# One GpSimd power in place of eight or more VectorE instructions per reciprocal root

### Which function is being tuned?

```python
def rmsnorm(x, g):
    y = x * lax.rsqrt(jnp.mean(x * x, axis=-1, keepdims=True) + EPS)
    return y * g
def layernorm_nogain(xf):
    xc = xf - jnp.mean(xf, axis=-1, keepdims=True)
    return xc * lax.rsqrt(jnp.mean(xc * xc, axis=-1, keepdims=True) + EPS)
...
h = rmsnorm(x, g_mix[i]); z = h @ w_in[i]
q, k, v, g, u, sv = jnp.split(z, cuts, axis=-1)
r = chunk_retention(rotary(q), rotary(k) * 128 ** -0.5, v)
y_ret = silu(g) * layernorm_nogain(r) * ret_norm_g[i]
y_sg = spatial_gating(gelu(u), gelu(sv), w_s[i], b_s[i], sg_norm_g[i])  # normalises sv
x = x + concat([y_ret, y_sg]) @ w_out[i]
x = x + square(relu(rmsnorm(x, g_ffn[i]) @ w_ff1[i])) @ w_ff2[i]
x = x + sigmoid(rmsnorm(x, g_ple[i]) @ w_ple_gate[i]) * (p[i] @ w_ple[i])
return rmsnorm(x, g_final)
```

### What was edited?

The function `rsqrt` took 0.5 (v + eps) and made 1/sqrt(v + eps) of it by an integer shift, an integer subtraction from a constant and three Newton steps, all on VectorE: 8 instructions for one column, 11 for four. Now it takes v + eps and is one `tensor_tensor` on GpSimd, with the operation `pow` and the exponent -0.5 read from a column of its own, `mhalf`. The scheduler's assumed duration for it is 0.15 us + 2.2 ns for each column. The halves in its five callers and in one table of constants become ones.

```diff
--- before.py
+++ after.py
@@ -254,7 +254,7 @@
         ROT[tp, :, 0, :] = CC[:, tp * TT:(tp + 1) * TT]
         ROT[tp, :, 1, :] = SW[:, tp * TT:(tp + 1) * TT]
     return dict(
-        DTm=DTm.reshape(128, 512).astype(f32), KD=KD.astype(f32), EPSQH=(0.5 * EPSQ).astype(f32),
+        DTm=DTm.reshape(128, 512).astype(f32), KD=KD.astype(f32), EPSQH=EPSQ.astype(f32),
         MASKT=MASKT.astype(f32), ROT=ROT,
     )
 
@@ -342,6 +342,7 @@
         self.EPSQH = sb("EPSQH_s", [128, 4], F32)
         self.bsT = sb("bsT_s", [128, 4], F32)
         self.NST = 12
+        self.mhalf = sb("mhalf", [128, 1], F32)
         self.st = sb("st", [128, self.NST, 16], F32)
         self.st6 = sb("st6", [128, 2, 4, 6], F32)
         self.mv = sb("mv", [128, 2, 4, 2], F32)
@@ -389,16 +390,8 @@
     def rsqrt(self, i, k):
 
         st, ky = self.st, [("st", i)]
-        a, y, t = st[:, i, 0:k], st[:, i, 4:4 + k], st[:, i, 8:8 + k]
-        self.ts(y.bitcast(I32), a.bitcast(I32), 1, None, ALU.logical_shift_right, None, ky, ky, n=1)
-        self.ts(y.bitcast(I32), y.bitcast(I32), -1.0, MAGIC, ALU.mult, ALU.add, ky, ky, n=1)
-        for _ in range(3):
-            if k == 1:
-                self.stt(t, y, a, y, ALU.mult, ALU.mult, ky, ky, n=1)
-            else:
-                self.tt("dve", t, y, y, ALU.mult, ky, ky, n=1)
-                self.tt("dve", t, t, a, ALU.mult, ky, ky, n=1)
-            self.stt(y, t, -1.5, y, ALU.add, ALU.mult, ky, ky, n=1)
+        a, y = st[:, i, 0:k], st[:, i, 4:4 + k]
+        self.tt("pool", y, a, self.mhalf[:, 0:1].to_broadcast([128, k]), ALU.pow, ky + ["mhalf"], ky, n=k)
         return y
 
     def norm(self, xs, b, which):
@@ -409,7 +402,7 @@
         x = self.xst[:, :] if xs is None else self.xb[:, xs, :]
         self.act(self.xsb[:, j, :], x, AF.Square, [xk], [jk, ("st", i)], n=1024,
                  scale=1.0 / 32.0, accum_out=st[:, i, 12:13])
-        self.ts(st[:, i, 0:1], st[:, i, 12:13], 0.5, 0.5 * EPS, ALU.mult, ALU.add, [("st", i)], [("st", i)], n=1)
+        self.ts(st[:, i, 0:1], st[:, i, 12:13], 1.0, EPS, ALU.mult, ALU.add, [("st", i)], [("st", i)], n=1)
         y = self.rsqrt(i, 1)
         self.act(self.xsb[:, j, :], x, AF.Identity, [xk, ("st", i)], [jk], n=1024, scale=y)
         self.transpose(self.A[which][:, :, b * 128:(b + 1) * 128], self.xsb[:, j, :],
@@ -486,6 +479,8 @@
     def setup(self):
         def ld(dst, src, key, nb=65536):
             self.dma("sp", dst, src, [], [key], "c_" + str(key), nb)
+        S = self.S
+        S.add("dve", lambda e: e.memset(self.mhalf[:, :], -0.5), writes=["mhalf"], dur=0.1)
         ld(self.gT[:, :], self.gT_d[:, :], "gT", 16384)
         self.ts(self.gT[:, 24:28], self.gT[:, 24:28], 0.5, None, ALU.mult, None, ["gT"], ["gT"], n=4)
 
@@ -581,7 +576,7 @@
                        reads=[mk], writes=[("st6", q)], dur=0.69)
             self.S.add("dve", lambda e, q=q: e.bn_aggr(out=self.mv[:, q, 0, :], in_=self.st6[:, q, 0, :]),
                        reads=[("st6", q)], writes=[("mv", q)], dur=0.17)
-            self.ts(self.st[:, i, 0:1], self.mv[:, q, 0, 1:2], 0.5, 0.5 * EPS, ALU.mult, ALU.add,
+            self.ts(self.st[:, i, 0:1], self.mv[:, q, 0, 1:2], 1.0, EPS, ALU.mult, ALU.add,
                     [("mv", q)], [sk], n=1)
             y = self.rsqrt(i, 1)
             self.ts(svg, svg, self.mv[:, q, 0, 0:1], y, ALU.subtract, ALU.mult, [mk, ("mv", q), sk], [mk], n=380)
@@ -661,7 +656,7 @@
             S.add("dve", lambda e, h=h: e.bn_aggr(out=self.mv[:, q, h, :], in_=self.st6[:, q, h, :]),
                   reads=[("st6", q, h)], writes=[("mv", q)], dur=0.16)
         i = self.turn("st", self.NST)
-        self.stt(self.st[:, i, 0:4], self.mv[:, q, :, 1], 0.5, self.EPSQH[:, :], ALU.mult, ALU.add,
+        self.stt(self.st[:, i, 0:4], self.mv[:, q, :, 1], 1.0, self.EPSQH[:, :], ALU.mult, ALU.add,
                  [("mv", q), "EPSQH"], [("st", i)], n=4)
         y = self.rsqrt(i, 4)
         j = self.turn("msc", 4)
```

### What did one profiled run look like?

One profiled execution on the slowest core, in us unless ns is written; L12 is line 12 of the kernel. 1 busy time (PEld: TensorE's weight loads), 2 busy tenths in 40 slices (PEclk: granted clock), 3 DMA queues, 4 the chain that ended last, 5 costly groups with the idle time before them and its releaser, 6 DMA issues.

```text
span 3401.6 us, 51767 instructions; the slowest of 8 cores (3373.8 to 3401.6 us)
## 1 busy us (share of the span) xinstructions
PE 3078.0 (90%) x14816; PEld 1393.1 (41%) x14816; DVE 1973.4 (58%) x6236; ACT 1082.5 (32%) x1717; POOL 917.4 (27%) x740
## 2 busy tenths in 40 slices
PE   2569898799999999999999999999999999999997
PEld 1224344344444444444444444444444444444443
DVE  3658446566466655557565564756566575646643
ACT  2232341422415243241424324142332414233232
POOL 1334032231322323132222213222231322223131
PEclk9789999899999999999999999999999999999998
DMA  9789995586858578685867858576686957667662
GB/s 261 218 223 276 283 289 163 137 237 163 240 167 224 172 189 233 165 244 149 216 193 187 234 160 239 159 218 191 180 248 170 237 153 203 203 180 229 173 189 87
DMA packets 493447, 687.43 MB, mean 202 GB/s; under 512 B 337136, under 2 KB 361840, under 8 KB 472688
## 3 DMA queue, kind: packets, MB, share of 16 engines
q1 hardware_dynamic: 484720, 679.93, 70.3%
q0 software_dynamic: 8448, 4.20, 1.4%
HBM read 547.71 MB, written 60.82 MB: 179 GB/s over the span
## 4 chain that ended last, share of the span: by engine, by line
PE 51%; DMA 15%; DVE 13%; issue 11%; SPq 6%; ACT 3%; POOL 1%; DVEq 1%; ACTq 0%; POOLq 0%
PE psF L384 25%; PE psM L384 25%; DVE st L376 4%; DMA xst<-x 4%; SPq L355 4%; DMA ringF<-fw 3%; DMA A<-xsb 3%; DVE rsc L365 2%; SPq L356 2%; ACT xsb L360 2%; DMA ringM<-mw 2%; DVE st L372 1%; DMA ktok<-qk 1%; DMA wple<-w_ff 1%; DVE msc L372 1%
## 5 line engine op out<-in xcount | busy, mean ns | idle before, releaser
L384 PE MATMUL psF<-A,ringF 128*128 128x512 bf16 x4096 | 913.9, 383 | 95.4 <-DMA A<-xsb 44.6
L384 PE MATMUL psM<-ringM,A 128*128 128x512 bf16 x4096 | 935.6, 383 | 66.4 <-DVE msc L372 24.5
L384 PE MATMUL psF<-ringF,hT 128*128 128x512 bf16 x4096 | 925.8, 380 | 12.0 <-ACT ringF L360 7.1
L384 PEld LDWEIGHTS psF<-A,ringF 128*128 128x128 bf16 x4096 | 399.7, 99 | 602.9 <-issue 143.6
L384 PEld LDWEIGHTS psM<-ringM,A 128*128 128x128 bf16 x4096 | 396.6, 98 | 576.5 <-issue 127.6
L365 POOL TENSOR_TENSOR hT<-fsc 128x512 bf16<-128x512 f32 x256 | 299.5, 1173 | 1111.3 <-ACT fsc L360 1111.1
L376 DVE SCALAR_TENSOR_TENSOR st<-st 128x1 f32<-128x1 f32 (+1 forms) x2112 | 531.9, 262 | 105.8 <-DVE st L376 6.2
L384 PEld LDWEIGHTS psF<-ringF,hT 128*128 128x128 bf16 x4096 | 393.9, 98 | 458.1 <-issue 20.3
L360 ACT ACTIVATE fsc<-psF 128x512 f32<-128x512 f32 x512 | 291.5, 592 | 287.0 <-PE psF L384 214.1
L365 DVE TENSOR_TENSOR hT<-fsc 128x512 bf16<-128x512 f32 x256 | 204.6, 801 | 249.0 <-ACT fsc L360 248.6
L365 DVE TENSOR_TENSOR rsc<-psM,rot 64x512 f32<-64x512 f32 (+1 forms) x384 | 264.6, 689 | 141.9 <-PE psM L384 133.0
(11 more groups left out here) (73 smaller groups left out, 1819.4 us busy)
## 6 DMA issues: line engine op xcount, KB each, us to landing
ringF<-fw SPq DMA_DIRECT2D x480, 512.0 KB, 5.1
ringM<-mw SPq DMA_DIRECT2D x150, 1024.0 KB, 5.6
xb<-x SPq DMA_DIRECT2D x64, 512.0 KB, 10.0
out<-xb SPq DMA_DIRECT2D x64, 512.0 KB, 7.3
xst<-x SPq DMA_DIRECT2D x60, 512.0 KB, 6.3
fw<-ringF SPq DMA_DIRECT2D x32, 512.0 KB, 6.9
mw<-ringM SPq DMA_DIRECT2D x10, 1024.0 KB, 10.7
wple<-w_ff SPq DMA_DIRECT2D x19, 512.0 KB, 7.6
```

Source lines behind the costliest of these rows:

```text
L384: last = e.matmul(o, l, r, start=s0, stop=s1)
```

### How fast was the old version?

| | |
|---|---|
| time, median of 3 runs | 3401.61 us (3396.34 to 3667.23) |
| the profiled execution: its own time, its span | 3403.14 us, 3401.6 us |
| TensorE (PE) busy | 3078.0 us, 90% |
| VectorE (DVE) busy | 1973.4 us, 58%, 6236 instructions |
| ScalarE (ACT) busy | 1082.5 us, 32% |
| GpSimd (POOL) busy | 917.4 us, 27%, 740 instructions |
| mean granted TensorE clock of the 8 cores | 0.976 to 0.979 |
| chain that ended last | PE 51%, DMA 15%, DVE 13%, issue 11%, SP queue 6%, ACT 3%, POOL 1% |

### What happened to the run time?

The edit saved 2.5% of the run time.

| | before | after |
|---|---|---|
| time, median of 4 runs each | 3407.22 us | 3320.26 us |
| profiled execution: span | 3401.6 us | 3320.1 us |
| TensorE busy | 3078.0 us, 90% | 3065.3 us, 92% |
| VectorE busy, instructions | 1973.4 us, 6236 | 1418.7 us, 2973 |
| GpSimd busy, instructions | 917.4 us, 740 | 1143.8 us, 1124 |

The ratio of after to before is 0.9753, with a 95% interval of 0.9714 to 0.9793: the kernel is 2.5% faster. One execution in four of either kernel took over 3600 us, with one die at a lower clock; the ratio, the difference of 83 us between the medians of the others (3401.61 and 3318.78 us) and the times of the experiments leave such executions out.

What follows compares the result with a forecast made beforehand. TensorE was taken to bound the kernel, with at most 149 us of steady idle time to win. Getting back 2 to 4 us per tile, about 3 x 14 = 42 us, gave 3360 us, within 3310 to 3405.

Steps and rivals of the forecast that it cites:

- what happened: The outcome faster by over 2%, given a chance of 0.22, against 0.70 for within 2% and 0.08 for slower.
- the steady stretch: The stretch of 14 or so token tiles where TensorE is busy for 2709 of 2858 us, leaving at most 149 us.
- The sum: Over the steady token tiles, 2 to 4 us of TensorE's idle time back per tile, about 3 x 14 = 42 us.
- The retention stage: Stage of a token tile where VectorE is busy 19.10 of 20 us, TensorE idle 2.1; VectorE would no longer be filled.
- The small steps: On VectorE, 3264 small dependent instructions of the roots go, at 155 to 262 ns well over 600 us of its time.
- A root: On VectorE, a root took 2 x 155 + 6 x 262 ns, 1.9 us, and more when mixed with other work.
- each norm: In each token tile's norms, the shorter root makes each about 1 us shorter, part of the 2 to 4 us.
- The estimate for a power: On GpSimd, 384 added instructions at 0.3 to 1.2 us each, 115 to 460 us on an engine 27% busy.
- The rival: Powers of 3 us or more put 1150 us in GpSimd's queue before TensorE's inputs, about 3480 us; slower by over 2%: 0.08.

### Why was the prediction right in its direction and too small in its size?

The main cause of the 2.5% is VectorE's queue, not the latency of a root and not the new order of the work. The kernel before had 3264 tiny instructions in the one queue that also has to free PSUM banks, square half of the hidden layer and feed the retention products. In versions of the kernel with plain DMAs for the transposes, where the change is worth 3.1 points at a fixed order of the queues (0.9949 to 0.9640 of the real kernel before), keeping the powers but putting the old steps back as idle work at their old places gave 0.9885: 2.45 points, about four fifths, come with VectorE's load, and 0.64 with the shorter root. With the idle steps made one-input instructions it was 0.9727: 1.58 of the 2.45 points are what two-input steps cost above one-input ones, for the most part time in which they stood still beside GpSimd (190 of 1920 lasted 1.04 us in the mean), and 0.87 are what the same number of one-input steps costs. This division was measured with the queues in the order of before; in the new order, in which the powers stood at 0.9674, it was not.

Such a stall can be read in the trace of before. These are VectorE's and GpSimd's instructions around one of GpSimd's products (start, us, instruction):

```profile
2752.43 0.21 DVE L376 SCALAR_TENSOR_TENSOR st<-st 128x1 f32<-128x1 f32 x1
...
2752.74 1.19 DVE L376 SCALAR_TENSOR_TENSOR st<-st 128x1 f32<-128x1 f32 x1
...
2756.68 0.21 DVE L376 SCALAR_TENSOR_TENSOR st<-st 128x1 f32<-128x1 f32 x1
...
2757.00 1.19 DVE L376 SCALAR_TENSOR_TENSOR st<-st 128x1 f32<-128x1 f32 x1
```

```profile
2752.66 1.26 POOL L365 TENSOR_TENSOR svn<-msc,sgg_s 128x512 bf16<-128x512 f32 x1 [11.06 <-DVE st L376]
2756.91 1.26 POOL L365 TENSOR_TENSOR svn<-msc,sgg_s 128x512 bf16<-128x512 f32 x1 [2.99 <-DVE st L376]
```

An instruction of one column takes 0.21 us here (the other kind of step 0.16), and 1.19 us when a GpSimd product has begun 0.08 or 0.09 us ahead of it; it ends as the product ends (2757.00 + 1.19 = 2758.19, 2756.91 + 1.26 = 2758.17). The Trainium skill, "SBUF — State Buffer", section "Who interferes with whom", says that a VectorE instruction with two inputs in SBUF contends with a GpSimd instruction that reads SBUF, that one with a single input outside the two-port modes does not, and that the second to issue blocks until the first is done. The rows above agree with it, and so does the run with one-input steps: of 1920 with one column none lasted over 0.156 us, where 190 two-input ones had been blocked. Of that run's one-input steps with four columns, 17 were blocked even so, for up to 1.28 us.

Point by point:

- The time lay in the stated range, 3310 to 3405 us; the likeliest case, 3360 us, was 40 us too high. The gain expected was 42 us (3401.61 to 3360), the measured one 83 us, and what happened had been given a chance of 0.22.
- That TensorE bounds the kernel and that only its idle time, some 149 us in the steady stretch, can be won held in the main: TensorE's own work nearly stayed (3078.0 and 3065.3 us busy), and its waits in two token tiles fell from 20.8 to 9.6 us.
- The sum was 3 us, within 2 to 4, for each of 14 steady tiles, and nothing else. The value for a tile came out: from the fourth to the sixteenth tile the period fell by 3.4 us on the slowest core (199.4 to 196.0), by 4.2 in the mean of the eight. What the sum left out is the start: before the fourth tile's load of `p` 30 of the profiled 81.5 us had been won, 20 of them in one stretch of some 500 matmuls (145.4 to 125.5 us), and 10.5 came after the sixteenth.
- That the value for a tile came out is in part luck. With plain DMAs for the transposes and the queues in the order of before, the powers shortened a steady tile by 6.4 us and won 14 us before it; in their own order they shortened it by 3.8 and won 36 before it. The prediction did not weigh that the order changes, and the new order gave back some 2.6 us in each tile of what the powers had won, and won 22 us more at the start.
- The retention stage was seen (VectorE busy for 21.65 of 22 us before, 18.7 after). What was missed is ScalarE's queue: it stands still until the root is there, and behind it stands the emptying of a PSUM bank that TensorE needs. TensorE's waits for that went from 20.3 us to 0.6 us, though neither the word root nor the word norm stands in that wait. Of the 16 such waits from 400 to 3100 us, ScalarE had just stood waiting for the root in 7, and for the next block of x, whose one buffer the same chain holds, in 7 others. With plain DMAs, the shorter root alone (old steps left at their old places) took this wait from 15.5 to 6.0 us. One place, before (start, us, instruction):

```profile
694.39 1.15 ACT L360 ACTIVATE xsb<-xst,st 128x1024 bf16<-128x1024 f32 x1 [2.89 <-DVE st L376]
695.44 2.06 ACT L360 ACTIVATE fsc<-psF 128x512 f32<-128x512 f32 x4
...
697.07 2.10 PE L384 MATMUL psF<-A,ringF 128*128 128x512 bf16 x9 [1.45 <-ACT fsc L360]
```

- The small steps were put at well over 600 us of VectorE's time. By their durations they are, but durations overlap: VectorE's busy time fell by 555 us.
- A root was taken for 1.9 us, the sum of its durations, and each norm for about 1 us shorter. In the spot below the norm's small part, from the start of the added epsilon to the start of the scaling, was 2306.18 - 2303.05 = 3.13 us before, and 2830.47 - 2829.53 = 0.94 us after. Of the 3.13 us some 0.6 are a stall: the first of the six steps lasted from 2303.83 to 2304.62, until GpSimd's square ended (2303.57 + 1.04). Without it the part took about 2.5 us, and the change makes it about 1.6 us shorter. The sum of durations leaves out the hand-overs: the dependent steps start 0.26 us apart though each lasts 0.15. Yet this term was the small one (0.64 of 3.1 points), so its error does not explain the miss. The rows before and after:

```profile
2303.05 0.15 DVE L372 TENSOR_SCALAR st<-st 128x1 f32<-128x1 f32 x1 [1.43 <-ACT xsb L360]
2303.31 0.15 DVE L371 TENSOR_SCALAR st<-st 128x1 int32<-128x1 int32 x1
2303.57 0.15 DVE L372 TENSOR_SCALAR st<-st 128x1 int32<-128x1 int32 x1
2303.57 1.04 POOL L365 TENSOR_TENSOR hT<-fsc 128x512 bf16<-128x512 f32 x1 [3.71 <-ACT fsc L360]
2303.83 2.26 DVE L376 SCALAR_TENSOR_TENSOR st<-st 128x1 f32<-128x1 f32 x6
2306.18 1.15 ACT L360 ACTIVATE xsb<-xst,st 128x1024 bf16<-128x1024 f32 x1 [1.90 <-DVE st L376]
```

```profile
2829.53 0.15 DVE L373 TENSOR_SCALAR st<-st 128x1 f32<-128x1 f32 x1 [2.08 <-ACT xsb L361]
2829.83 0.55 POOL L366 TENSOR_TENSOR st<-st,mhalf 128x1 f32<-128x1 f32 x1 [0.26 <-DVE st L373]
2830.47 1.15 ACT L361 ACTIVATE xsb<-xst,st 128x1024 bf16<-128x1024 f32 x1 [0.35 <-POOL st L366]
```

- The estimate for a power, 0.3 to 1.2 us, held: 0.64 us in the mean, 245 us in all. The rival, a power of 3 us or more that would clog GpSimd's queue and give 3480 us, did not come.
- Not weighed at all was that the order of every queue changes, because the scheduler takes a power for 0.15 us. For the total it mattered little, 14 us within overlapping intervals: with powers in the order of before the plain-DMA kernel took 3267.6 us, with powers in their own order 3281.5 us. The kernel with Newton steps in the new order was not run.

### What carries over to other kernels?

In a kernel bound by TensorE, an engine that is busy for 58% of the time can still cost per cents, because it works through one queue in order; price what a change takes out of that queue where it is full, and look also at waits that name other tiles. When a group's mean is far above that of its like (262 against 155 ns for one column), ask why before using it as a price: here most of the excess was time blocked beside GpSimd, paid by one in ten of the two-input instructions on tiny tiles. Look too at what stands in another engine's queue behind the instruction that waits for the chain. For a chain of dependent tiny instructions count the distance of their starts, not their durations. And sum a gain over the start of the kernel as well as over its steady tiles.

### What did the runs show of the hardware that was not expected?

- A GpSimd power over one column of 128 partitions took 549 ns in the median (538 at least), one over 4 columns had a mean of 1028 ns.
- The same VectorE load at other places in the queue cost very different things: as one chain at each root, in the order of after, 3654.3 us, spread over its old places, in the order of before, 3345.2 us, at nearly the same busy time of VectorE (1964.7 and 1945.6 us). The mean granted clock of TensorE was 0.946 to 0.950 in the first and 0.979 to 0.982 in the second, and TensorE was busy for 3166.5 against 3061.4 us with the same matmuls: 105 of the 314 us between the two profiled spans.
- Taking the steps away did not make every VectorE instruction cheaper: the final norm's multiply over 1024 columns went from 1285 to 1982 ns in the median. It now waits for a power, and when that ends GpSimd goes on with its next product before VectorE starts. One such place in the trace of after (start, us, instruction):

```profile
2802.08 0.55 POOL L366 TENSOR_TENSOR st<-st,mhalf 128x1 f32<-128x1 f32 x1 [1.29 <-ACT xsb L361]
2802.60 1.04 POOL L366 TENSOR_TENSOR hT<-fsc 128x512 bf16<-128x512 f32 x1
2802.75 1.97 DVE L377 SCALAR_TENSOR_TENSOR xb<-xb,st,gfin_s 128x1024 f32<-128x1024 f32 x1 [0.81 <-POOL st L366]
```

The multiply begins 0.15 us after the square and takes 0.7 us longer than its 1.28. Of the 64 multiplies in the trace of after, the 48 that began beside a running GpSimd instruction all took 1.97 us or more, and the 16 that did not took 1.28. That it is blocked is read from this alone, no run took the square away.
